# Encoder layer on eight cores: row maxima ahead of the low parts where the attention begins, the attention outputs in two banks, and a new order of VectorE's and ScalarE's work in each unit

### Which function is being tuned?

```python
h = rmsnorm(x, norm1_g)
qa, ka, va, qb, kb, vb = split(h @ w_in)          # 8 heads of 64 in each group; kb, vb: 2 heads
qa, ka, qb, kb = (rmsnorm(each head, its gain) for each)
oa = neighbourhood_attn(qa, ka, va, rpb_a)        # 8 x 16 window on a grid of width 64, meta keys, bias
ob = windowed_gqa(qb, kb, vb, t5_table, sink_b)   # +-128 window, meta keys, T5 bias, sink logit
x = x + concat(rmsnorm(oa), rmsnorm(ob)) @ w_out
h = rmsnorm(x, norm2_g)
x = x + (silu(h @ w_gate) * (h @ w_up)) @ w_down
```

### What does the change do?

Three things. Where the attention begins, VectorE takes the maxima of units 1, 2 and 3 ahead of several low parts of the projections, and ScalarE the exponential of unit 2 ahead of the loop. The attention outputs go to bank 7 for even heads and for heads 1 and 3, and to banks 3, 5 and 4 for the other odd ones, so that `values(g)` waits only for the last sum that read its own bank. In each unit of the loop VectorE makes the low part ahead of the sum of an output, and ScalarE copies an output's half last, behind the exponential and the high part.

```diff
--- before.py
+++ after.py
@@ -379,7 +379,11 @@
         def turned_bank(n):
             return turn_bank(n)[:, 0:CHUNKS * ROWS].rearrange("p (c q) -> p c q", q=ROWS)
 
-        O_BANK, AUX = 7, 5
+        AUX = 5
+
+        def o_bank(g):
+
+            return {5: 3, 7: 3, 9: 3, 11: 3, 13: 5, 15: 4}.get(g, 7)
 
         def spread_bank(group, half):
 
@@ -655,6 +659,7 @@
                 step_root(s_ - 1)
                 exponent(n)
                 step_high(s_ - 1)
+            exponent(2)
 
             def probs_high(n):
 
@@ -677,7 +682,7 @@
                 if g == 4:
 
                     act.wait_ge(w_used, len(V_PANELS) + len(PROJ))
-                act.activation(mix_of(g // 2)[own_half(h), :], one(O_BANK)[HD:P, 0:NQ], ACT.Copy).then_inc(o_half, 1)
+                act.activation(mix_of(g // 2)[own_half(h), :], one(o_bank(g))[HD:P, 0:NQ], ACT.Copy).then_inc(o_half, 1)
 
             def group_square(group, half):
                 act.wait_ge(norm_dve, 5 * group + 3 + half)
@@ -700,17 +705,17 @@
                     act.activation(mixh[:, c, :], mix_of(c), ACT.Copy).then_inc(mix_hi, 1)
 
             for n in range(UNITS + 4):
+                if 2 < n < UNITS:
+                    exponent(n)
+                if n and n - 1 < UNITS:
+                    probs_high(n - 1)
                 if n >= 5 and n % 2 == 1:
                     out_half((n - 5) // 2)
-                if 1 < n < UNITS:
-                    exponent(n)
-                if n == 0:
+                if n == 1:
                     step_root(LAST_Q)
-                if n and n - 1 < UNITS:
-                    probs_high(n - 1)
-                if n == 1:
+                if n == 2:
                     step_high(LAST_Q)
-                if n == 2:
+                if n == 3:
                     weight_hi(INDEX["vb", 0])
                 if n == 4:
                     step_square(KB_STEP)
@@ -938,13 +943,18 @@
                     step_low(s_ - 1)
             step_mean(LAST_Q - 2)
             highest(0)
+            weight_lo(INDEX["kb", 0])
             step_norm(LAST_Q - 2)
-            weight_lo(INDEX["kb", 0])
-            step_low(LAST_Q - 3)
             step_mean(LAST_Q - 1)
             highest(1)
+            step_norm(LAST_Q - 1)
+            highest(2)
+            step_low(LAST_Q - 3)
+            step_mean(LAST_Q)
             step_low(LAST_Q - 2)
-            step_norm(LAST_Q - 1)
+            step_norm(LAST_Q)
+            highest(3)
+            step_low(LAST_Q - 1)
 
             def vb_low(t):
 
@@ -962,7 +972,7 @@
             def out_sum(g):
                 dve.wait_ge(o_half, g + 1)
                 dst = mix_of(g // 2)[own_half(g % HEADS), :]
-                dve.tensor_tensor(dst, one(O_BANK)[0:HD, 0:NQ], dst, ALU.add).then_inc(o_out, 1)
+                dve.tensor_tensor(dst, one(o_bank(g))[0:HD, 0:NQ], dst, ALU.add).then_inc(o_out, 1)
 
             def group_inverse(group):
                 dve.wait_ge(expd, PER_GROUP * (group + 1))
@@ -995,20 +1005,15 @@
                 dve.tensor_tensor(mixl[:, c, :], mix_of(c), f32(mixh[:, c, :]), ALU.subtract).then_inc(mix_lo, 1)
 
             for n in range(UNITS + 4):
-                if 1 < n < UNITS:
+                if 3 < n < UNITS:
                     highest(n)
-                if n == 0:
-                    step_mean(LAST_Q)
-                    step_norm(LAST_Q)
-                if n == 1:
-                    step_low(LAST_Q - 1)
+                if n >= 2 and n - 2 < UNITS:
+                    probs_low(n - 2)
                 if n >= 5 and n % 2 == 1:
                     out_sum((n - 5) // 2)
-                if n >= 2 and n - 2 < UNITS:
-                    probs_low(n - 2)
                 if n == 2:
                     step_low(LAST_Q)
-                if n == 3:
+                if n == 4:
                     weight_lo(INDEX["vb", 0])
                 if n == 6:
                     step_mean(KB_STEP)
@@ -1280,9 +1285,11 @@
                 group, h = divmod(g, HEADS)
                 hi, lo = pt_h[group][g % 3], pt_l[group][g % 3]
                 pe.wait_ge(p_lo, 2 * g + 2)
-                if g:
-                    pe.wait_ge(o_out, g)
-                o = one(O_BANK)
+
+                last = max((i for i in range(g) if o_bank(i) == o_bank(g)), default=None)
+                if last is not None:
+                    pe.wait_ge(o_out, last + 1)
+                o = one(o_bank(g))
                 if g == 0:
 
                     pe.wait_ge(mean_eps, LAST_Q + 1)
```

### Where does the old version spend its time?

The page is one execution under the profiler, slowest core; times in us unless marked ns, Lnnn a source line. Parts: engine busy times, 40 slices in busy tenths (PEclk is TensorE's granted clock), DMA queues, the critical chain, the costliest instruction groups (busy, mean ns, idle before and its releaser), DMA issues.

```text
span 358.2 us, 5908 instructions; the slowest of 8 cores (355.3 to 358.2 us)
## 1 busy us (share of the span) xinstructions
PE 337.2 (94%) x2182; PEld 311.9 (87%) x2182; DVE 257.5 (72%) x476; ACT 226.8 (63%) x429; POOL 12.8 (4%) x12
## 2 busy tenths in 40 slices
PE   8799999999699987998999899999999999999995
PEld 6587778888598865877999899999999999999995
DVE  2794468977847766787387798888888888757652
ACT  3982767677648778797368676666666665545430
POOL 3000000000000202201000000000000000000000
PEclk9999999999879996999999999999999999999999
DMA  7984149431324053603745488666667666576600
GB/s 183 315 306 123 59 155 279 156 133 59 123 80 132 1 159 113 189 4 89 265 136 219 132 280 268 207 225 231 202 219 226 212 214 232 185 250 211 179 12 24
DMA packets 21260, 60.75 MB, mean 170 GB/s; under 512 B 2400, under 2 KB 4960, under 8 KB 21232
## 3 DMA queue, kind: packets, MB, share of 16 engines
q1 hardware_dynamic: 21232, 60.38, 53.0%
HBM read 59.52 MB, written 0.85 MB: 169 GB/s over the span
## 4 chain that ended last, share of the span: by engine, by line
PE 73%; DVE 11%; ACT 10%; issue 3%; DMA 2%; SPq 0%; ACTq 0%; DVEq 0%
PE bank L1421 30%; PE bank L1422 14%; PE bank L343 6%; PE bank L345 6%; PE bank L344 6%; DVE w_lo L879 3%; PE bank L1259 3%; ACT w_hi L536 2%; PE bank L1274 2%; DMA x_raw<-x_win 2%; DVE ka L865 1%; PE bank L1330 1%; DVE probs L924 1%; ACT root L575 1%; ACT probs L604 1%
## 5 line engine op out<-in xcount | busy, mean ns | idle before, releaser
L879 DVE TENSOR_TENSOR w_lo<-w_raw,w_hi 128x1024 fp32r<-128x1024 f32 (+1 forms) x88 | 106.9, 1218 | 29.9 <-ACT w_hi L536 29.2
L536 ACT ACTIVATE w_hi<-w_raw 128x1024 fp32r<-128x1024 f32 (+1 forms) x92 | 96.2, 1047 | 22.8 <-PE bank L1422 21.0
L1421 PE MATMUL bank<-x_hl,w_hi 128*128 128x416 f32 x352 | 106.8, 369 | 1.2 <-DVE w_lo L879 1.2
L1422 PE MATMUL bank<-x_hl,w_lo 128*128 128x208 f32 x352 | 91.2, 259 | 0.0
L1421 PEld LDWEIGHTS bank<-x_hl,w_hi 128*128 128x128 f32 x352 | 66.3, 188 | 2.1 <-DVE w_lo L879 1.5
L1422 PEld LDWEIGHTS bank<-x_hl,w_lo 128*128 128x128 f32 x352 | 67.4, 191 | 0.0
L1421 PE MATMUL bank<-hidden_hl,w_hi 128*128 128x416 f32 x176 | 53.3, 368 | 0.0
L1422 PE MATMUL bank<-hidden_hl,w_lo 128*128 128x208 f32 x176 | 45.6, 259 | 0.0
L343 PE MATMUL bank<-xh,w_hi 128*128 128x208 f32 (+3 forms) x128 | 43.3, 338 | 1.6 <-DVE w_lo L879 1.6
L345 PE MATMUL bank<-xh,w_lo 128*128 128x208 f32 (+3 forms) x128 | 40.9, 319 | 0.0
L344 PE MATMUL bank<-xl,w_hi 128*128 128x208 f32 (+3 forms) x128 | 40.7, 318 | 0.0
(11 more groups left out here) (137 smaller groups left out, 538.2 us busy)
## 6 DMA issues: line engine op xcount, KB each, us to landing
w_raw<-panels SPq DMA_DIRECT2D x91, 512.0 KB, 4.6
bias<-table_a SPq DMA_DIRECT2D x16, 208.0 KB
bias<-table_b SPq DMA_DIRECT2D x16, 208.0 KB
x_raw<-x_win SPq DMA_DIRECT2D x7, 408.0 KB, 10.2
x_res<-x_win SPq DMA_DIRECT2D x1, 832.0 KB, 7.2
y_out<-y_sb SPq DMA_DIRECT2D x8, 104.0 KB, 2.8
w_raw<-panels SPq DMA_DIRECT2D x2, 256.0 KB, 3.8
x_raw<-x_win SPq DMA_DIRECT2D x1, 256.0 KB, 4.6
```

The costliest lines, as they stand in the source:

```text
L536: act.activation(hi_lo(p)[0][:, cols], raw(p)[:, cols], ACT.Copy).then_inc(w_hi_done, 1)
L879: dve.tensor_tensor(lo[:, cols], raw(p)[:, cols], f32(hi[:, cols]), ALU.subtract).then_inc(w_lo_dve, 1)
L1421: pe.matmul(out, w[0], hl.rearrange("p a q -> p (a q)"), start=start, stop=False, skip_group_check=True)
L1422: return pe.matmul(out[:, 0:NQ], w[1], hl[:, 0, :], start=False, stop=stop, skip_group_check=True)
```

### How long did it take before?

| | us |
|---|---|
| time, median of 3 runs (lowest to highest) | 361.28 (360.84 to 361.74) |
| profiled execution, its own time | 360.0 |
| span of its slowest core (all cores: 355.3 to 358.2) | 358.2 |
| PE busy | 337.2 (94%) |
| PE weight loads busy | 311.9 (87%) |
| DVE busy | 257.5 (72%) |
| ACT busy | 226.8 (63%) |

### What was expected?

The prediction took TensorE's path, not always fed in the attention stage, to set the end. Entry -5 us and loop +3 us summed to -2 us, giving 359.3 us, range 355.8 to 363.0.

### What happened to the run time?

New time over old: 1.0145, so slower.

The changed kernel takes 366.23 us (median of 4 runs, 365.63 to 367.36), the kernel before 361.06 us beside it (360.71 to 361.74): a ratio of 1.0145, 95% interval 1.0113 to 1.0176. It is slower by 5.2 us.

The account below looks back on a forecast made before the run.

Parts of the forecast that it names:

- The entry: Start of attention: taking unit 2's maximum some 6 us earlier gains 4 to 5 us by unit 4, clock included.
- The loop: Units from 5 on: the new order makes 13 pairs take 61 us, against 58 before, giving back 3 us.
- this very chain: Loop, every two units: exponential, high part, half, sum, maximum, exponential, high part follow one another, 4.1 us.
- 8 by estimate: Loop: ScalarE's extra copies and VectorE's key work on the chain add about 8 us in all.
- the prediction's way to the other side: Loop: chain starves TensorE in every pair, its clock falls, loss 7 us rather than 3: 363.3 us; slower overall 0.27.
- The banks: Attention outputs: the second bank for O takes little off, as outputs are read long before the next odd head.
- -5 against +3: Whole kernel: 5 us gained at the entry against 3 us given back in the loop, sum -2 us.

### Why was the prediction wrong?

**The main cause.** The change moved ScalarE's copy of half of an output behind the exponential and the high part of its unit, and left VectorE's sum, which waits for that copy, ahead of the next unit's maximum. As each engine works through its list in order, this closes a chain that the data doesn't have: exponential, high part, copy, sum, next maximum, next exponential. The stretch from unit 6's maximum to unit 31's went from 56.3 to 63.4 us on the slowest core, and became 5.0 to 7.4 us longer on each of the eight. With the sum moved behind the next maximum, and nothing else of the changed kernel touched, it took 56.7 us and the kernel 0.9861 (0.9817 to 0.9904) of the time before, against 1.0145 with the change as made. With the copy put first again it took 55.8 us and the kernel 354.3 and 354.6 us.

**The entry: right.** The prediction said that the earlier maxima save 4 to 5 us, of TensorE's 3.44 us wait and of the low clock behind it. From unit 0's maximum to unit 6's the changed kernel took 18.7 us rather than 23.4, and the granted clock from 90 to 105 us was 1.00 rather than 0.79 and 0.73. On the other seven cores, which had taken 22.2 to 22.4 us before, it took 18.7 too. Alone, the entry made the kernel 5.0 us faster (ratio 0.9862, 0.9821 to 0.9902).

**The loop: the right mechanism, too small.** The prediction named this very chain, with 4.1 us for two units, and took it for a loss of 3 us; it was 7.1 us in the changed kernel, and 8.1 with the new order and the banks alone. This is the step that failed. The 4.1 us held for a pair with nothing else in it: from the exponential of unit 25 (154.74 us) to that of unit 27 (158.74 us) it was 4.0, where the kernel before took 3.53. What was too small was all else on the chain. By the prediction's own count, 13 pairs from unit 5's exponential to unit 31's, the kernel before took 57.9 us, the prediction said 61, and the changed kernel took 66.0. The chain itself is 53.3 of that, so 12.7 us stood beside it, where the prediction had 8 by estimate for ScalarE's copies and VectorE's work on the keys. Most of this loss of 8.1 us sits in four pairs with other work in them: 2.4 us from unit 13 to 15 (a panel on TensorE), 1.6 from 23 to 25 (squares of the outputs on ScalarE), 2.1 from 27 to 31 (the outputs' norm and split).

One term was left out altogether: the high part ahead of the copy waits for TensorE's transposes of its unit, which stand behind TensorE's scores and panels. From unit 13's exponential to unit 15's ScalarE waited 2.10 us for them, and the round took 5.94 us, against 3.50 before. TensorE's clock made this round dearer: right behind waits of 0.70 and 1.27 us the panel ahead of the transposes ran at a granted clock of 0.50 and took 2.56 us; the kernel before ran it at 1.00 in 1.44. The clock of 0.83 and 0.84 from 130 to 150 us is no part of the loss, as the kernel before had 0.84 and 0.82 there.

**The end of the stage: not in the sum.** Entry and loop together make 361.3 - 4.7 + 7.1 = 363.7 us, the prediction's way to the other side almost to the size (it said 363.3). The measured 366.2 holds some 2.5 us more. In the profiled execution the slowest core took 3.6 us longer from unit 31's maximum to the end: 2.2 us up to the last sum of an output (from 7.6 to 9.8), and 1.4 us behind it. The cores divide here. Four of them, the slowest included, had a low clock a second time between 175 and 190 us and took 3.5 to 3.6 us longer than before; the other four had 1.00 there and took 0.7 to 0.8 us longer. So most of this goes with the second low clock. Why only some cores had it, and how the 2.5 us of the median runs divide, was not measured.

**The banks: not told apart.** The prediction gave the second bank little. No run had it alone. The changed kernel with the copy first was about 1.2 us under the entry alone (354.3 and 354.6 against 355.1 and 356.1 us); that holds both the banks and the low part ahead of the sum, and rests on two runs each.

**The weighing.** The chance of 0.56 for faster rested on -5 against +3. Both were read from the same rows, but the gain was a wait that the trace had in full, and the loss a chain that no trace had yet shown, priced without TensorE's part in it. Such a price is too low rather than too high. With a loss of at least 3 us against a gain of 5, slower deserved more than 0.27, and the upper end of 363.0 was too low.

The Trainium skill, in Perfetto Trace Analysis, section Optimization Strategy, says to take the gaps of the engine in question, find the semaphore each waits on and the instruction that raises it, and make that start sooner. By that rule the trace agrees: TensorE's waits for a maximum in the changed kernel (7.2 us in 9 waits from 84 to 180 us) lead to the maximum that VectorE had listed behind the sum. With the sum moved behind it they were 3.1 us in 3 waits, and the loss was gone.

### What carries over to other kernels?

On an engine that runs its list in order, what stands behind a wait counts as much as what waits. An operation moved later on one engine must be followed to its consumer on the next, and to what that engine has listed behind the consumer: if the loop's next step is there, the two engines take turns. Put the step that feeds the loop (here the maximum) ahead of the consumer of the late result. Price a chain that a change closes as a lower bound, since every other wait on it adds to it, and test the parts of a change by themselves: here one saved 5.0 us and another cost 9.4.

### What did the runs show of the hardware?

TensorE's granted clock fell without a long standstill. In the changed kernel TensorE stood 0.70 and 1.27 us between 119 and 122.4 us, and from 122.94 to 125.50 us its clock was 0.50. Near the end of the stage it stood 1.82 us for an exponential, up to 167.47 us; from 168 to 174 us, though busy throughout, it had 0.50. Then it had 1.00 for some 6 us, and 0.50 again from 181 to 184 us, with TensorE busy all the time since the first fall. 1.00 and 0.50 are the two levels, 2.4 and 1.2 GHz, and an average such as 0.86 from 160 to 170 us is a mix of them.

A starved loop goes with a low clock behind it. Behind 160 us all eight cores had it in the changed kernel, and all eight with the new order and the banks alone. No core had it in the kernel before, with the entry alone, or with the sum behind the next maximum; with the copy first again two cores had it. Each is one profiled execution.

The Trainium skill (TensorE: Matmul & The Clock Gate, section A second HAM failure mode: psum-queue depth-cycling) tells of a kernel whose short but frequent idle times between groups of matmuls made the clock go back and forth between those two levels. The falls near 122 and 167 us, behind waits of under 2 us, agree. The one near 181 us had no such idle time before it, and its cause stays open.
